# Expert pair 0 of a mixture layer: rows gathered early plus one-hot products, and the value rests on one engine

## The diff under test

Start: the GpSimd part of the value weights' split is dropped; ScalarE rounds all four parts and VectorE makes all four rests. The steps of the norm are reordered: the sum of squares of the next tile comes ahead of the split of the present one, and its gain behind it. A value item runs all eight high-by-high products, then high-by-rest, then rest-by-high.

Pair 0: for each tile two one-hot comparisons per token (`own_slots`) place the tile's tokens in the 128 slots of pair 0. A small product over tiles 0 to 2 gives the token indices of those slots (`first_table`), and the gather of pair 0 reads them from rows 0 to 383 of u2d, ahead of the rest of the routing. The rows of tiles 3 and 4 are brought to their slots by one-hot products out of the row tiles on chip (`own_rows`), and VectorE adds them to the transposed gathered rows (`first_rows_in`). The table of all pairs is built between the two halves of the first gate's products (`first_gate`); the gather of pair 1 is the first that uses it.

```diff
 for _t in range(2, NT):
     job(_t - 1, "x_mean", _t)
+    if _t + 1 < NT:
+        job(_t - 1, "x_square", _t + 1)
     job(_t - 1, "u_split", _t)
     if _t + 1 < NT:
-        job(_t - 1, "x_square", _t + 1)
+        job(_t - 1, "x_gain", _t + 1)
...
-for _w in (("pick_second", NT - 2), ("ranks", NT - 2), ("ffn_norm", NT - 1), ("place_tile", NT - 2), ("hots", 0, NT - 1),
-           ("ffn_turn", NT - 1), ("logits", NT - 1), ("table", 0, NT - 1), ("pick_group", NT - 1),
-           ("pick_first", NT - 1), ("pick_second", NT - 1), ("ranks", NT - 1), ("place_tile", NT - 1),
-           ("hots", NT - 1, NT), ("table", NT - 1, NT), ("slots", 0), ("weights", 0)):
+for _w in (("first_table", 0), ("pick_first", NT - 2), ("ffn_norm", NT - 1), ("pick_second", NT - 2),
+           ("ffn_turn", NT - 1), ("ranks", NT - 2), ("place_tile", NT - 2), ("own_slots", NT - 2),
+           ("logits", NT - 1), ("own_rows", NT - 2), ("pick_group", NT - 1), ("pick_first", NT - 1),
+           ("pick_second", NT - 1), ("ranks", NT - 1), ("place_tile", NT - 1), ("own_slots", NT - 1),
+           ("own_rows", NT - 1), ("hots", 0), ("first_gate", 0), ("slots", 0), ("weights", 0)):
     job(_e, *_w)
...
                 elif kind == "v":
                     o0, rows_n = TT[hh]
+                    uh, ur = (x[:, :, o0:o0 + rows_n] for x in (u_high_r, u_rest_r))
                     for k in range(KD):
-                        if k == 2 and hh < NT - 1:
-                            x_mean(hh + 1)
...
-                        m = product(bank[0:rows_n, :], (uh, ur), (v_high[:, k, :], v_rest[:, k, :]), k)
+                        pe.matmul(bank[0:rows_n, :], uh[:, k, :], v_high[:, k, :], start=k == 0, stop=False)
+                    x_mean(hh + 1)
+                    for k in range(KD):
+                        pe.matmul(bank[0:rows_n, :], uh[:, k, :], v_rest[:, k, :], start=False, stop=False)
+                    pe.wait_ge(S["ut_r"], hh + 1)
+                    for k in range(KD):
+                        m = pe.matmul(bank[0:rows_n, :], ur[:, k, :], v_high[:, k, :], start=False, stop=k == KD - 1)
...
+            def first_table(_):
+
+                pe.wait_ge(S["u2t_r"], NT - 1)
+                pe.wait_ge(S["own_r"], NT - 2)
+                for t in range(NT - 2):
+                    m = pe.matmul(zb[:, 1, 0:1], own_hot[t], tok_f[:, t:t + 1], start=t == 0, stop=t == NT - 3)
+                m.then_inc(S["first_ps"], 1)
+
+            def own_rows(t):
+
+                n = TT[t][1]
+                rows = xg.rearrange("s (p k) -> s k p", k=KD)
+                own = u2[t % 2].rearrange("s (p k) -> s k p", k=KD)
+                pe.wait_ge(S["own_r"], t + 1)
+                for k in range(KD):
+                    m = pe.matmul(za[:, k // 4, (k % 4) * P:(k % 4 + 1) * P], own[0:n, k, :], own_hot[t][0:n, :],
+                                  start=t < NT - 1 and k % 4 == 0, stop=t == NT - 1, skip_group_check=True)
+                    if t == NT - 1 and k % 4 == 3:
+                        m.then_inc(S["own_ps"], 1)
+                if t == NT - 2:
+                    wait_drained(pe, NITEM - 2)
+                    wait_drained(pe, NITEM - 1)
+                    pe.wait_ge(S["xg_in"], 16)
+                    for k in range(KD):
+                        m = pe.transpose(pj[:, k // 4, (k % 4) * P:(k % 4 + 1) * P], rows[:, k, :], ident)
+                    m.then_inc(S["xt2_ps"], 1)
...
+            def first_gate(_):
+                gate(0, (0, 0), 2, range(KD // 2))
+                table()
+                gate(0, (0, 0), 2, range(KD // 2, KD))
...
-            pe.wait_ge(S["routed"], 2)
-            turn_rows(0, 0)
-            gate(0, (0, 0), 0)
-            expert_pair(0, 0, ahead=(1, 0), behind=0)
-            expert_pair(1, 1, ahead=(0, 1), behind=1)
+            expert_pair(0, 2, ahead=(1, 0), behind=0)
+            expert_pair(1, 0, ahead=(0, 1), behind=1)
...
+            def own_slots(t):
+
+                link(dve.tensor_scalar(own_place, col[:, t, :], 0.0, 2.0 * P, ALU.is_gt, ALU.mult))
+                link(dve.tensor_tensor(own_place, own_place, place[:, t, :], ALU.add))
+                if t == NT - 1:
+                    dve.wait_ge(S["first_ps"], 1)
+                link(dve.tensor_scalar(own_hot[t], row_iota, own_place[:, 0:1], None, ALU.is_equal))
+                dve.scalar_tensor_tensor(out=own_hot[t], in0=row_iota, scalar=own_place[:, 1:2], in1=own_hot[t],
+                                         op0=ALU.is_equal, op1=ALU.add).then_inc(S["own_r"], 1)
...
+            def first_rows_in():
+                dve.wait_ge(S["xt0_in"], 1)
+                for q, done in enumerate(("xt2_a", "xt2_d")):
+                    dve.wait_ge(S["own_ps"], q + 1)
+                    v = xT[2][:, 4 * q:4 * q + 4, :]
+                    dve.tensor_tensor(v, v, za[:, q, :].rearrange("p (k l) -> p k l", k=4), ALU.add
+                                      ).then_inc(S[done], 1)
...
+            x_gain(0)
             x_square(0)
-            x_square(1)
+            x_gain(1)
             x_mean(0)
             v_split(0)
             u_split(0)
             v_split(1)
             x_mean(1)
+            v_split(2)
+            v_split(3)
+            x_square(2)
             u_split(1)
-            x_square(2)
+            x_gain(2)
...
-            last_v = slice(KD - 2, KD)
-            pool.wait_ge(unit_in[3], 16)
-            pool.tensor_copy(v_high[:, last_v, :], v_raw[:, last_v, :]).then_inc(S["v_high_p"], 1)
-            for j in reversed(range(NVD, NVP)):
-                ks = slice(2 * j, 2 * j + 2)
-                pool.wait_ge(*((S["high_r"], j + 1) if j < NVP - 1 else (S["v_high_p"], 1)))
-                pool.tensor_tensor(v_rest[:, ks, :], v_raw[:, ks, :], v_high[:, ks, :], ALU.subtract
-                                   ).then_inc(S["v_rest_p"], 1)
...
+                rows = T if before else (NT - 2) * P
+                pool.indirect_dma_start(out=xg, out_offset=None, in_=u2d[0:rows, :], in_offset=bass.IndirectOffsetOnAxis(
+                    ap=idx_now if before else first_idx, axis=0), bounds_check=rows - 1,
                     oob_is_err=False).then_inc(S["xg_in"], 16)
 
             expert_pair(0, (0, 0), before=False)
+            pool.wait_ge(S["lg_ps"], NT - 1)
+            pool.iota(tok_no, [[1, NT * P]], base=-TOK0, channel_multiplier=0).then_inc(S["ids_r"], 1)
+            pool.wait_ge(S["routed"], 1)
```

More of the change, by code:

```diff
@@ L153 @@
 NVP = 4
-NVD = 2
 FIRST_SLOT = 2 * NSLOT
@@ L483, in trunk_and_experts @@
         u2T = [at(u2T_off + D * i, KD, P) for i in range(2)]
+        own_hot = [att_mask, neg_l, neg_ones]
+        row_iota, row_iota_i = region("row_iota", P, P, F32), ssd_mask.bitcast(I32)
         hot_at = merged_off + D
@@ L519, in trunk_and_experts @@
         take(-cut[0] % 8)
+        own_hot += [at(take(P), P), own_hot[0]]
         slot_hot = region("slot_hot", take(NT * P), NT * P)
@@ L586, in trunk_and_experts @@
         tab = tiny(NPC).bitcast(I32)
+        first_idx = tiny(1).bitcast(I32)
+        own_place = tiny(2)
         slot_tok = tiny(NPC)
@@ L883, in item @@
                             j = k // 2
-                            pe.wait_ge(*((S["rest_r"], j + 1) if j < NVD else (S["v_rest_p"], NVP - j)))
+                            pe.wait_ge(S["rest_r"], j + 1)
                         m = pe.matmul(bank, uh[:, k, :], v_rest[:, k, :], start=False, stop=k == KD - 1)
+                elif kind == "v" and packed(it):
+                    for k in range(KD):
+                        m = two_passes(bank, u_pack[:, k, :], (v_high[:, k, :], v_rest[:, k, :]), k)
                 elif kind == "v":
                     o0, rows_n = TT[hh]
+                    uh, ur = (x[:, :, o0:o0 + rows_n] for x in (u_high_r, u_rest_r))
                     for k in range(KD):
-                        if k == 2 and hh < NT - 1:
-                            x_mean(hh + 1)
[L891 to L894, removed]
-                        m = product(bank[0:rows_n, :], (uh, ur), (v_high[:, k, :], v_rest[:, k, :]), k)
+                        pe.matmul(bank[0:rows_n, :], uh[:, k, :], v_high[:, k, :], start=k == 0, stop=False)
[5 more added lines that the diff above has]
+                        m = pe.matmul(bank[0:rows_n, :], ur[:, k, :], v_high[:, k, :], start=False, stop=k == KD - 1)
                 elif kind == "z":
@@ L1187, in into, with gate @@
                     m.then_inc(S[done], 1)
-            def gate(i, turn, spare):
+            def gate(i, turn, spare, ks=range(KD)):
                 par, n_turn = turn
@@ L1218, in expert_pair @@
                         pe.wait_ge(S["hidt_r"], i)
-                    turn_rows(i + 1, 1 - spare)
+                    else:
+                        pe.wait_ge(S["routed"], 2)
+                    turn_rows(i + 1, max(1 - spare, 0))
                 if behind > 0:
@@ L1224, in expert_pair @@
                     pe.wait_ge(S["gate_mul"], i + 1)
```

(104 more changed lines are left out.)

36 lines of the change are left out of this document (14 added, 22 removed).

## The computation

```python
def rmsnorm(x, g):
    return x * lax.rsqrt(jnp.mean(x * x, axis=-1, keepdims=True) + EPS) * g

def token_mixers(u, lp, past):
    proj = u @ lp['w_in']              # q, k, v and the inputs of two recurrent branches
    ...
    merged = (gates[:, :, 0] * (o_a @ wbo[:SB_WIDTH]) + ...)
    return merged @ lp['w_out'], ...

def hier_moe(u, w_rg, b_rg, w_re, b_re, w_eg, w_eu, w_ed):
    g_sel = jnp.argmax(uf @ w_rg + b_rg, axis=-1)              # 1 of 4 groups
    top_v, top_i = lax.top_k(e_in, TOP_K)                      # 2 of its 8 experts
    gate = jax.nn.softmax(top_v, axis=-1) * p_group_of_g_sel
    ...
    def run_block(args):                                       # rows of one expert
        xb, e = args
        return (jax.nn.silu(xb @ w_eg[e]) * (xb @ w_eu[e])) @ w_ed[e]
    out = zeros.at[t_buf].add(y_buf * w_buf[:, None])

h = x + token_mixers(rmsnorm(x, g_mix), ...)
h = h + hier_moe(rmsnorm(h, g_ffn), ...)
return rmsnorm(h, g_final), new_states
```

## The kernel as it stood

| what | value |
|---|---|
| time, median of 3 runs | 1175.19 us (1174.61 to 1176.34) |
| profiled execution: own time | 1173.44 us |
| its span | 1171.7 us |
| PE busy | 1095.4 us, 93% |
| DVE busy | 543.9 us, 46% |
| ACT busy | 324.4 us, 28% |
| POOL busy | 213.9 us, 18% |
| HBM traffic over the span | 227 GB/s |

### Its profile

The page is one execution under the profiler, slowest core; times in us unless marked ns, Lnnn a source line. Parts: engine busy times, 40 slices in busy tenths (PEclk is TensorE's granted clock), DMA queues, the critical chain, the costliest instruction groups (busy, mean ns, idle before and its releaser), DMA issues.

```text
span 1171.7 us, 16551 instructions
## 1 busy us (share of the span) xinstructions
PE 1095.4 (93%) x6568; PEld 770.2 (66%) x6568; DVE 543.9 (46%) x985; ACT 324.4 (28%) x543; POOL 213.9 (18%) x220
## 2 busy tenths in 40 slices
PE   5899999999999999999999679999999999988997
PEld 3799778789988899999999534444333333333343
DVE  7623877763356655434435722333333333323336
ACT  3313434443466434434331201111111111110113
POOL 4000332324223356532220000000000000000000
PEclk9999999999999999999999769999999999999999
DMA  6132111111312112242273589899999999999992
GB/s 264 63 120 83 51 55 55 55 37 37 123 41 68 57 54 90 65 153 91 73 289 134 218 314 423 352 427 427 427 428 428 428 426 428 428 428 427 425 409 89
DMA packets 32786, 263.40 MB, mean 225 GB/s; under 512 B 4912, under 2 KB 5040, under 8 KB 19664
## 3 DMA queue, kind: packets, MB, share of 16 engines
q1 hardware_dynamic: 27520, 250.36, 53.1%
q0 software_dynamic: 2784, 6.44, 1.5%
q10 hardware_dynamic: 2416, 5.69, 1.3%
HBM read 258.50 MB, written 7.64 MB: 227 GB/s over the span
## 4 chain that ended last, share of the span: by engine, by line
PE 66%; DMA 20%; DVE 9%; issue 2%; ACT 2%; POOL 0%; SPq 0%; DVEq 0%; ACTq 0%; POOLq 0%
DMA arena<-in_w_expert_up 19%; PE za L1184 14%; PE pj L819 11%; PE pj L820 11%; PE pj L821 11%; PE zb L1199 4%; PE pj L853 2%; DVE arena L1958 1%; PE zb L965 1%; PE pj L825 1%; PE zb L1069 1%; PE pj L826 1%; PE ms L1106 1%; PE oa L993 1%; PE za L1045 1%
## 5 line engine op out<-in xcount | busy, mean ns | idle before, releaser
L1184 PE MATMUL za<-arena 128*64 128x512 f32 x1024 | 232.5, 608 | 22.8 <-DMA arena<-in_w_expert_up 21.0
L819 PE MATMUL pj<-u_high_r,ring_r 128*128 128x288 f32 x736 | 223.3, 303 | 0.1
L820 PE MATMUL pj<-u_rest_r,ring_r 128*128 128x288 f32 x736 | 216.7, 294 | 0.0
L821 PE MATMUL pj<-u_high_r,ring_r 128*128 128x288 f32 x736 | 216.7, 294 | 0.0
L1184 PEld LDWEIGHTS za<-arena 128*64 128x64 f32 x1024 | 73.7, 140 | 172.5 <-issue 140.8
L819 PEld LDWEIGHTS pj<-u_high_r,ring_r 128*128 128x128 f32 x736 | 138.1, 188 | 13.0 <-issue 11.0
L820 PEld LDWEIGHTS pj<-u_rest_r,ring_r 128*128 128x128 f32 x736 | 138.1, 188 | 0.6
L821 PEld LDWEIGHTS pj<-u_high_r,ring_r 128*128 128x128 f32 x736 | 138.0, 188 | 0.0
L1795 DVE TENSOR_TENSOR ring_r<-ring,ring_r 128x1024 fp32r<-128x1024 f32 x62 | 78.1, 1265 | 89.8 <-ACT ring_r L1362 89.8
L1199 PE MATMUL zb<-arena 128*64 128x512 f32 x512 | 113.6, 595 | 3.8 <-DMA arena<-in_w_expert_down 1.4
L1199 PEld LDWEIGHTS zb<-arena 128*64 128x64 f32 x512 | 36.2, 137 | 74.2 <-issue 71.5
(11 more groups left out here) (444 smaller groups left out, 1984.2 us busy)
## 6 DMA issues: line engine op xcount, KB each, us to landing
arena<-in_w_expert_gate SPq DMA_DIRECT2D x32, 2048.0 KB, 26.6
arena<-in_w_expert_down SPq DMA_DIRECT2D x32, 2048.0 KB, 17.0
arena<-in_w_expert_up SPq DMA_DIRECT2D x28, 2048.0 KB, 18.1
ring<-in_unit_tiles SPq DMA_DIRECT2D x62, 512.0 KB, 3.3
arena<-in_w_expert_up SPq DMA_DIRECT2D x4, 1024.0 KB, 17.2
x_flat<-in_x_cols SPq DMA_DIRECT2D x4, 512.0 KB, 7.7
ring<-in_v_tiles SPq DMA_DIRECT2D x2, 1024.0 KB, 8.4
arena<-in_unit_tiles SPq DMA_DIRECT2D x4, 512.0 KB, 3.3
```

What stands on the lines that cost most here:

```text
L819: pe.matmul(out, left[0], right[0], start=k == 0, stop=False)
L820: pe.matmul(out, left[0], right[1], start=False, stop=False)
L821: return pe.matmul(out, left[1], right[0], start=False, stop=k == last - 1)
L1184: m = pe.matmul(za[j * BLK:(j + 1) * BLK, b, :], xT[spare][:, k, j * BLK:(j + 1) * BLK], rhs, start=k == 0, stop=k == KD - 1)
```

## Measured

The kernel now needs 0.56% less time.

The changed kernel took 1166.71 us (median of four, 1164.04 to 1172.04), the kernel before 1175.39 us beside it; the recorded ratio is 0.9944, 95% interval 0.9923 to 0.9964. The first profile of the changed kernel fell on the slowest of the four executions (1172.04 us); a second one, from 1166.35 us, stands with the experiments.

The account below looks back on a forecast made before the run. VectorE was taken to bound the start, TensorE the projections, the expert weight stream the end; 6 us (start) plus 4 us (pair 0), less about 1.5 us for delays, gave 1166.5 us, range 1160 to 1172.

Parts of the forecast that it names:

- 6 us from the start: Start: all four rests on VectorE and squares reduced while ScalarE rounds were to gain 6 us in all.
- 4 us from pair 0: Routing: earlier gather and first gate, less table's products, weights' products (2.31 us) and own-slot work, were to leave about 4 us.
- 1.5 us off for delays: Whole kernel: about 1.5 us taken off the sum of 10 us for delays.
- 2.8 us were forecast: Value rests at the start: about 5.3 us of wait and stretch to go, two rests (2.5 us) to be added.
- three hidden waits of 1.07 us: Norm at the start: reducing the next squares while ScalarE rounds hides about 1.07 us on three tiles, about 3.2 us.
- the gain travels on: Projections after the start: bound by TensorE, unit weights ahead of it, so the start's 6 us should carry on.
- the 3.12 us before one rest: Start: one VectorE rest starts 3.12 us late and takes 3.42 us; wait and stretch, about 5.3 us, were to go.
- The first gate near 679 us: Routing: with most rows gathered while VectorE routes tiles 3 and 4, first gate moves from 686.66 to near 679.
- the way to the other side: Early gather lands late against saturated weight stream, transposes hold last ranks, start gains nothing: 1179 us; slower given 0.04.
- An earlier first gate moves the stream too: Expert weight stream: idle stretches before 760 us and half the first down weights awaiting the gather let it move earlier.

## Review

### Why the time was right and half of the sum was not

The main cause of the measured gain is the start: all four rests of the value weights on VectorE, the norm's steps in a new order, and the value products by passes. With that part alone the kernel took 0.9945 of the time before, about 6.5 us less; the whole change measured 0.9944 and, again, 0.9951. Pair 0's part alone (early gather, one-hot row products, table inside the first gate) measured 0.9985 with an interval that reaches 1.0001.

The forecast time of 1166.5 us was met by 1166.71 us, but its sum was not: 6 us from the start, 4 us from pair 0, 1.5 us off for delays, 8.5 us in all. The first term came out at about 6.5 us and the second at next to nothing, and by the ratios the whole change gained 6.6 us and, again, 5.8 us. That the time still agreed to 0.2 us is luck: the kernel before took 1175.39 us beside that run, and 1173.5 and 1173.7 us in the later measurements.

- **The start, 6 us: right in size and in its path.** The first product of the value projection's last tile, which ends this stage, moved from 47.60 to 41.03 us with the start's part alone; 0.5 us of that is a load that landed earlier in that profile. Moving all rests to VectorE alone gave 3.3 us of it (44.28 us) where 2.8 us were forecast, and 0.9961 of the time before, a gain of 4.6 us. The norm's order and the products by passes gave the other 3.3 us, where three hidden waits of 1.07 us had been counted as 3.2 us; a stretch at a granted clock of 0.69 in the profile of the rests alone blurs this split. The three waits were not all the order's: moving the rests had already hidden one, and two of 1.13 and 1.12 us were left to hide. That the gain travels on was right too: 6.1 us were left at the first gate product of the experts, 600 us later.
- **What held VectorE was half seen.** The forecast took the 3.12 us before one rest as a wait. The timeline shows no wait: VectorE was busy with another subtraction, of the normed input, which took 3.40 us instead of 1.23 because GpSimd subtracted at the same time. Three VectorE instructions paid, 8.9 us in place of 3.7; with GpSimd's part taken away each took 1.22 us. The Trainium skill, page "SBUF — State Buffer", section "Who interferes with whom", states that a VectorE instruction with two inputs in SBUF contends with a GpSimd instruction that reads SBUF; on the same page of the Trainium skill, section "SBUF: two separate sides", it stands that the one that starts first keeps the shared ports for its whole instruction and the other stands still. The trace agrees: each of the three ended 1.07 to 1.08 us after a GpSimd instruction had ended (12.73, 16.05 and 19.39 us).
- **The first gate near 679 us: met in time, but not for the reasons given.** This product of pair 0 started at 678.64 us and, in a second profile, at 677.28 us. Most of that came from the start: with the start's part alone it stood at 680.60. The forecast had worked out its 7.7 us from pair 0's part, and that part alone moved the gate by 3.4 us (686.66 to 683.22). The early gather ran beside a weight stream of 400 to 440 GB/s and took 11.8 to 12.1 us instead of 5.68; TensorE waited up to 1.5 us for it, and its transposes then stood ahead of the last ranks. The forecast had named that as the way to the other side; it happened, but cost only part of the lead. The two sets of one-hot row products, 4.2 us each at a granted clock of about 0.50, were left out of the sum.
- **"About 4 us remain" for pair 0: the step that failed.** From the first gate to the transposes of pair 1 the kernel before took 16.9 us, pair 0's part alone 18.3: the small products that make the table of all pairs and the weights of the slots, 1.3 us each, now lie on that path, and a shorter stretch at half the clock gave part of it back (granted clock 1.00 from 688 us on, before from 696 us). A lead of 2.0 us was left there, and 0.9 us when the up weights landed that the next long wait was for (832.5 us against 833.4).
- **"An earlier first gate moves the stream too": wrong as far as the lead goes.** With pair 0's part alone the load of pair 2's up weights was issued 2.0 us earlier and landed no earlier: TensorE waited 2.31 us for it and started the products at 749.01 us against 748.51, without a wait, before. With the whole change it waited 2.15 us and started at 743.08, against 741.12 with the start alone. At the next long wait for up weights the two were level (landed at 826.3 and 826.0 us, 833.4 before). So the stream, not the first gate, set the time from there. That the stream has no slack was shown by holding the second half of the first down weights until the table: the gate started 1.1 us later than in the changed kernel's first profile, the stream stood still from 680 to 684 us, TensorE waited 3.0 us more for rows and weights of pair 1, and the kernel went back to 0.9985.

Open is what exactly delays the stream ahead of pair 2's up weights. The last norm's gain, 512 KB, now moves in that stretch; cutting it to one row gave 0.9941 against 0.9951, within the intervals, and no wait for those weights in the one profile taken. Why the early gather took twice as long was not tested by a run of its own either. Pair 0's share of the whole change is therefore told as next to nothing, with an uncertainty of about 3 us.

### What to carry to other kernels

Work moved to an idle engine can slow the engine it was meant to relieve: look at the same instruction's duration with and without the helper (here 3.4 against 1.2 us) before counting the helper as free. A lead in front of a weight stream without slack was worth, here, only what it moved the stream's loads; follow such a lead from mark to mark (first product, next pair, next weights) until it is spent. And time the parts of a change apart, each against the kernel before in the same measurement: a total that comes out right can hide a term that brought next to nothing.

### What had not been expected of the hardware

- A VectorE subtraction of 128x1024 took 2.06 to 3.42 us while GpSimd rounded or subtracted tiles of the same size, and 1.22 us without; GpSimd's two subtractions took 6.57 us together. In the chain of waits 3.12 us of this stood as "issue", as if the engine had been idle.
- A gather of 128 rows of 4 KB took 5.68 us in the kernel before, 6.6 and 6.5 us with only the start or only the rests changed, and 11.8 to 12.1 us when it was issued 4 us or less behind a new run of weight loads, beside a stream of 400 to 440 GB/s.
- Eight one-hot row products, 16 matmul instructions of 128x128 in float32, took 4.1 to 4.2 us at a granted clock of 0.50 to 0.59. The first 16 matmuls of the first gate took 5.4 to 6.5 us, most of it at half the clock, and the next 16, at the full clock, 3.65 us.
